# Taking both softmax maxima of a differential-attention unit in one VectorE instruction

### What is the reference?

```python
s = einsum('bqhmd,bkhmd->bhmqk', qb, kf) * DIFF_SCALE + rel_bias_for(rel_bias, n)[None, :, None]
s = where(n >= 0, s, -inf)
a = softmax(s, axis=-1)                  # over the keys, for each of the two maps m
p = a[:, :, 0] - lam * a[:, :, 1]
out = einsum('bhqk,bkhe->bqhe', p, vf)
```

### What does the change do?

One `tensor_reduce` over a 3-dimensional view of `pS` writes the maxima of both maps, after the scores of both; before, each map had its own instruction, behind its own scores. Both exponentials wait for that one instruction. In the short units the two maps of a unit now lie in neighbouring banks (0 and 1, or 2 and 3), where they were two banks apart; the long units keep their places.

```diff
@@ s_at
                 if tail(u):
                     return L * m
-                return 1024 * m + (512 * (u % 2) if small(u) else 0)
+                return 1024 * (u % 2) + 512 * m if small(u) else 1024 * m
@@ ScalarE
                 def expo(u, m):
                     nk = keys(units[u][0])
-                    act.wait_ge(max_done, 2 * u + (2 if tail(u) else m + 1))
+                    act.wait_ge(max_done, u + 1)
@@ VectorE
                 def maxima(u):
                     nk = keys(units[u][0])
-                    for m in range(2):
-                        dve.wait_ge(scores_done, 2 * u + (2 if tail(u) else m + 1))
-                        dve.tensor_reduce(sm[:, u % 2, m:m + 1], pS[:, s_at(u, m):s_at(u, m) + nk], AX.X, ALU.max,
-                                          negate=True).then_inc(max_done, 1)
+                    step = s_at(u, 1) - s_at(u, 0)
+                    both = pS[:, s_at(u, 0):s_at(u, 0) + 2 * step].rearrange("p (m x) -> p m x", m=2)
+                    dve.wait_ge(scores_done, 2 * u + 2)
+                    dve.tensor_reduce(sm[:, u % 2, 0:2], both[:, :, 0:nk], AX.X, ALU.max,
+                                      negate=True).then_inc(max_done, 1)
```

### What did one profiled run look like?

One profiled execution on the slowest core, in us unless ns is written; L12 is line 12 of the kernel. 1 busy time (PEld: TensorE's weight loads), 2 busy tenths in 40 slices (PEclk: granted clock), 3 DMA queues, 4 the chain that ended last, 5 costly groups with the idle time before them and its releaser, 6 DMA issues. The chain is left out here.

```text
span 1140.7 us, 23645 instructions
## 1 busy us (share of the span) xinstructions
PE 949.7 (83%) x8207; PEld 745.4 (65%) x8207; DVE 580.2 (51%) x985; ACT 462.1 (41%) x1251; POOL 278.2 (24%) x436
## 2 busy tenths in 40 slices
PE   4898899887999988798889993467777798856998
PEld 3897699555676555566666783356666677535886
DVE  4777552554455343445554424466688884345221
ACT  4744342322233332323434342456678763214100
POOL 1010300223332321233222203564564621000000
PEclk9999999999999989899999997577899999867999
DMA  7456933889899777899889625411212200007231
GB/s 216 140 167 194 363 105 92 293 315 346 285 314 350 258 256 236 287 330 333 308 289 316 228 77 160 149 43 52 70 52 56 59 24 10 1 8 245 91 111 51
DMA packets 139315, 207.56 MB, mean 182 GB/s; under 512 B 21314, under 2 KB 83388, under 8 KB 139196
## 3 DMA queue, kind: packets, MB, share of 16 engines
q1 hardware_dynamic: 118300, 138.39, 37.4%
q0 software_dynamic: 20832, 67.60, 17.3%
q10 hardware_dynamic: 64, 0.07, 0.0%
HBM read 181.54 MB, written 24.45 MB: 181 GB/s over the span
## 5 line engine op out<-in xcount | busy, mean ns | idle before, releaser
L553 POOL DMA_DIRECT2D vraw<-in_cache_v x256 | 137.3, 536 | 513.7 <-PE po L919 436.5
L823 PE MATMUL pz<-wh,xTh 128*128 128x256 f32 (+1 forms) x576 | 174.8, 303 | 3.6 <-DVE wl L1014 3.6
L1097 DVE STREAM_TRANSPOSE kx<-kraw 128x2048 f32<-128x2048 f32 x64 | 147.6, 2307 | 45.5 <-DMA kraw<-in_cache_k 44.6
L823 PE MATMUL pz<-wh,xTl 128*128 128x256 f32 (+1 forms) x576 | 165.0, 286 | 0.0
L823 PE MATMUL pz<-wl,xTh 128*128 128x256 f32 (+1 forms) x576 | 164.8, 286 | 0.0
L823 PEld LDWEIGHTS pz<-wh,xTh 128*128 128x128 f32 (+1 forms) x576 | 108.6, 189 | 36.4 <-issue 23.9
L823 PEld LDWEIGHTS pz<-wh,xTl 128*128 128x128 f32 (+1 forms) x576 | 109.0, 189 | 0.0
L823 PEld LDWEIGHTS pz<-wl,xTh 128*128 128x128 f32 (+1 forms) x576 | 108.6, 188 | 0.0
L819 PE MATMUL pz<-xTh,wh 128*128 128x384 f32 (+1 forms) x288 | 101.1, 351 | 0.0
L1674 PE MATMUL pS<-ks,qs 128*128 128x512 f32 (+5 forms) x288 | 79.6, 430 | 20.6 <-DVE bl L2179 19.3
L819 PE MATMUL pz<-xTh,wl 128*128 128x384 f32 (+1 forms) x288 | 95.0, 330 | 0.0
(11 more groups left out here) (230 smaller groups left out, 1861.2 us busy)
## 6 DMA issues: line engine op xcount, KB each, us to landing
kraw<-in_cache_k SPq DMA_DIRECT2D x256, 256.0 KB, 5.5
vraw<-in_cache_v POOLq DMA_DIRECT2D x256, 256.0 KB, 5.3
wraw<-in_w_in SPq DMA_DIRECT2D x112, 128.0 KB, 5.5
out<-nat SPq DMA_DIRECT2D x32, 128.0 KB, 3.4
wraw_o<-in_w_out SPq DMA_DIRECT2D x8, 512.0 KB, 5.0
vraw<-in_x_prompt SPq DMA_DIRECT2D x7, 512.0 KB, 4.0
xr<-in_x_prompt SPq DMA_DIRECT2D x7, 512.0 KB, 3.6
out<-xr SPq DMA_DIRECT2D x7, 512.0 KB, 2.6
```

Source lines behind the costliest of these rows:

```text
L553: pool.dma_start(vraw[:, t % VR, n, :], page_rows(cache_v, page)).then_inc(v_in[t % VR], 16)
L823: ins = pe.matmul(z[0:r, 0:CB], a[:, k, P * x:P * x + r], b[:, w, :], start=(n == 0), stop=(n == 3 * KT - 1))
L1097: dve.transpose(kx[:, GRP * g:GRP * g + GRP, :].rearrange("p n x -> p (n x)"), kraw[:, t % KR, :, :].rearrange("p n x -> p (n x)")).then_i ...
```

### How fast was the old version?

| | before |
|---|---|
| median of 3 runs | 1144.68 us (1138.29 to 1147.85) |
| profiled execution, its time / its span | 1142.4 us / 1140.7 us |
| PE (TensorE) busy | 949.7 us, 83% |
| DVE (VectorE) busy | 580.2 us, 51% |
| ACT (ScalarE) busy | 462.1 us, 41% |
| DVE, the maxima (L2026), 66 instructions | 48.5 us, mean 768 ns |
| attention stage, 700 to 1040 us: PE / DVE / ACT busy of 340 us | 240.1 / 216.5 / 189.2 us |

### What was predicted before the run?

The prediction took the attention loop as bound by exponentials that follow the turned map's copy, hardly by the maxima. Some 10 us added in 16 long units, a quarter absorbed, gave 1144.7 + 7.5 = 1152 us, 8 in 10 between 1143 and 1160.

### What happened to the run time?

The kernel now needs 1.0% more time.

The kernel takes 1156.49 us (median of 20 runs, 1149.71 to 1166.09) against 1143.58 us (median of 20 runs) before: ratio 1.0103, 95% interval 1.0084 to 1.0123, or +11.8 us (9.6 to 14.1). The profiled execution has a span of 1153.5 us.

What follows compares the result with a forecast made beforehand.

Steps and rivals of the forecast that it cites:

- Where the time is bound: Attention loop: the first exponential follows the copy of the turned map; ScalarE waited for the maxima only 3 times, 25.8 us.
- the fixed part of single reduces: VectorE's maxima: about 0.15 us fixed per reduce, 5 us over 33 units, nearly all off the path.
- What is added per unit: Long attention units: first exponential waits for both maps' scores and maxima, starting about 1.2 us later at 1024 keys.
- The eight units of 640 and 768 keys: Shorter long attention units: about 0.3 us lost in each of eight, from 0.2 us at 640 keys.
- The absorption: Attention loop: a quarter of some 10 us is absorbed where recurrence steps hold the loop anyway.
- The sum: Attention stage: eight units at about 1.0 us and eight at about 0.3 give some 10 us, a quarter absorbed.
- The carry to the end: After attention: what is lost reaches the end, because the output projection's weights arrive only after this stage; 1152 us.
- The rival: Most long units: the turned map's copy keeps gating, VectorE's 5 us saving reaches the end, 1140 us; no chance given.

### Why the time came out as it did

The main cause: in the long units (640 to 1024 keys) the first exponential no longer overlaps the second map's scores and maximum. It waits for one instruction that starts only when both maps are written and then takes both, 2.29 us at 1024 keys, while the copy of the turned map, which the exponential used to follow at once, is done 1.0 us after that instruction starts. ScalarE idles up to 1.3 us per long unit, 11.4 us in the 16 of them, where it idled 0.1 us before. Since ScalarE's exponentials, VectorE's combining and TensorE's turning form one loop, most of each gap moves all that follows. The first exponentials fall behind by 11.7 us from the last short unit to the last unit of 1024 keys; the measured difference is 11.8 us (ratio 1.0103, interval 1.0084 to 1.0123), and the spans of the two profiled executions lie 12.8 us apart. With the long units' two instructions put back, and the change left in the short units, the kernel took 1146.35 us against 1143.87 before and 1156.49 with the whole change.

The forecast was 1152 us, 7.5 us more than the 1144.7 of three runs before, within 1143 to 1160; measured were 1156.49, in the range. It gave 0.70 to a change within 1% and 0.26 to a slower kernel; at 1.0103 the ratio lies at that border, and its interval reaches to both sides. Point by point:

- Where the time is bound: the forecast held that the exponentials follow the copy of the turned map and hardly ever wait for the maxima, so that a shorter VectorE gains nothing. Right. VectorE was busy 2.8 us less with the maxima, not the 5 us that the forecast took from the fixed part of single reduces, and the short units, which got only that gain, show none of it: after minus before moves from -0.83 us at the second unit to -0.68 at the last short one. The Trainium skill says in Perfetto Trace Analysis, Optimizing Scalar/DVE Operations, that grouping can help if the engine is saturated, and that where it isn't but causes bubbles elsewhere, breaking up instructions may let work complete sooner. The traces agree: VectorE was busy 51% of the span (64% of the attention stage), and the grouping made the bubbles.
- What is added per unit: the forecast took the new start as the second map's scores plus one 2.2 us instruction and got about 1.2 us at 1024 keys, 1.0 us on average over the eight units of 896 and 1024. Right in size: those eight lost 8.0 us, 4.40 of it at 1024, and idled 8.5. The path is only half of it. VectorE waited for the scores in 8 of the 16 long units; in the others, two of the four of 1024 keys among them, its own earlier work held it longer than the scores, and the second map's maximum in front of the exponential made the gap alone (1.01 us in each of these two). That both paths come out near 1 us at 1024 keys is luck for the forecast.
- The eight units of 640 and 768 keys: the forecast gave them 0.3 us each, 2.4 in all, from a look at 640 keys alone. About right in sum, and only by the mean: ScalarE idled 0.9 us in the four of 640 keys and 2.0 in the four of 768, where both maxima take 1.76 us and outlast the path over the turned copy in every unit. Start times moved otherwise, 0.13 and 3.57 us, for two reasons beside the change. TensorE's granted clock was 0.50 from 866 to 869 us after and 1.00 before (below), which delayed the next copy of a turned map by 0.95 us. And a collision of VectorE with GpSimd (below) adds up to 0.75 us at 768 keys and takes up to 0.48 us away at 640.
- The absorption: the forecast took a quarter of the sum off, 2.5 us, for units in which the recurrence's steps hold the loop anyway. There is such absorption, of about 2 us. Counted as steps of the start time, the first exponentials of the long units fall back by 12.4 us; at five places, three of them ScalarE's wait for the recurrence's output, 2.0 us come back. In a unit of 768 keys that wait is 0.25 us before and gone after:

```profile
863.34 0.60 ACT L1949 ACTIVATE og<-gA 128x512 f32<-128x512 f32 x1 [0.25 <-PE gA L1760]
```

```profile
863.03 0.60 ACT L1949 ACTIVATE og<-gA 128x512 f32<-128x512 f32 x1
```

- The sum: this is where the forecast was too small. Before the cut it had 10.4 us (8 and 2.4), where the steps came to 12.4; and in the profiled execution some 1.3 us net came from the clock, the collision and smaller moves, for which the forecast had no row. With the 2.0 us that came back, that makes 11.7 us where the forecast had 7.5. Whether the clock and the collision fall as they did in every run after the change isn't shown.
- The carry to the end: that what is lost stays lost, because the output projection's weights arrive after the attention. Right. From 990 to 1040 us the DMA share was 0.28 before and 0.05 after, so the transfers moved back with the attention, and the 10.9 us by which the last unit is late stand in the end time.
- The rival, that the copy keeps gating and VectorE's saving reaches the end at 1140 us, holds in the short units, but for one wait of 0.18 us, and in one unit of 640 keys. In the other 15 long units the maxima gate, and no part of VectorE's saving reached the end.

Beyond the forecast, the experiments show that the two new waits don't cost a sum. With only the wait for both maps' scores the kernel was 1.002 times the time before (0.999 to 1.0049), with only the wait for both maxima 1.0075 (1.0047 to 1.0103), and with both, still as two instructions, 1.017 (1.0125 to 1.0215). The late start alone fits into the slack, since TensorE turns the previous map behind the same scores: in one 1024-key unit VectorE then started 0.88 us late and ScalarE idled 0.23 us. With the second maximum in front of the exponential the slack is used up, and a late start counts nearly in full: in that unit VectorE started 1.06 us late, and 0.49 us of idle time became 1.36. The idle time before the first exponentials of the long units says the same without the spread of the runs: 0.6 us with the one wait, 6.5 with the other, 12.7 with both.

Left open: why the kernel with the change in the short units alone is still 1.0032 (1.0006 to 1.0057) of the time before, although its last attention unit starts its exponentials within 0.3 us of before; and why the four runs with both waits came to 1.017, against 1.0103 for the change, although ScalarE idles only 1.3 us more there (12.7 against 11.4).

### What carries over to other kernels?

Merging two small instructions also merges their waits: the first consumer then starts behind the last producer. Before merging, read what the consumer waited for; if it wasn't this engine, there is nothing to gain, and the loss per pass is the merged end minus the release that gated it before, taken at each size. The merged start is the later of the last producer and the engine's own earlier work. Where two new waits share one slack, cost them together, not one by one.

### What did the hardware show beside this?

A second reduce behind a first costs little in elapsed time. Each 128x1024 reduce shows 1.22 us, but a pair in a row took 2.36 us, and the one instruction over both took 2.29 us:

```profile
L2026 DVE TENSOR_REDUCE sm<-pS 128x1 f32<-128x1024 f32 x8 | 9.5, 1221 | 0.3 <-PE pS L1674 0.2
```

```profile
L2027 DVE TENSOR_REDUCE sm<-pS 128x2 f32<-128x2048 f32 x4 | 9.2, 2292 | 2.6 <-PE pS L1674 2.6
```

So 0.07 us per merged pair is all there was to save, not the 0.15 us that the single durations suggest; instructions in a row overlap in the records. The view over two maps of `pS` ran at the same rate per column as a single map: from 512 to 2048 columns in all it went from 0.69 to 2.29 us, and a single map from 256 to 1024 columns from 0.42 to 1.22 us, 1.04 and 1.05 ns per column.

VectorE's `scalar_tensor_tensor` of one element per partition in `combine` took 0.22 us as a rule, but up to 1.0 us at some places where GpSimd ran beside it. In the kernel before, VectorE and then GpSimd:

```profile
915.21 0.98 DVE L2039 SCALAR_TENSOR_TENSOR sm<-sm,lam 128x1 f32<-128x1 f32 x1
```

```profile
914.89 1.28 POOL L1565 TENSOR_TENSOR mixT<-mixT,gdT 128x512 f32<-128x512 f32 x1 [3.21 <-ACTq L1914]
```

It ended at 916.19, just behind GpSimd's 916.17. After the change a unit of 768 keys has it that hadn't (0.97 us at 884.58, GpSimd ending at 885.52), and one of 640 keys has half of it (0.52 us, 1.00 us before). So up to 0.75 us of the difference at 768 keys is this, and up to 0.48 us is missing from that at 640; one 896-key unit has it in both kernels. The Trainium skill, SBUF — State Buffer, SBUF: two separate sides, says that a VectorE operation with two SBUF inputs and a GpSimd operation that reads SBUF exclude each other for a whole instruction; these two records agree.

TensorE's granted clock fell from 1.00 (2.4 GHz) to 0.50 (1.2 GHz) for short stretches of the long units, and not at the same places in each execution. Before and after, from 866 to 869 us (behind the length the busy us and number of PE, PEld, DVE, ACT and POOL, then the granted clock):

```profile
866.00:869.00 3.00, 2.97 (x18) 2.69 (x18) 1.99 (x6) 2.97 (x13) 0.08 (x1) 1.00 0.24 59
```

```profile
866.00:869.00 3.00, 3.00 (x10) 2.43 (x10) 0.86 (x4) 2.94 (x15) 0.00 (x0) 0.50 0.37 94
```

The same four products of the recurrence took 1.03 us before and 1.91 us after:

```profile
866.35 1.03 PE L1780 MATMUL gA<-vg,kd 128*128 128x256 f32 x4
```

```profile
866.11 1.91 PE L1780 MATMUL gA<-vg,kd 128*128 128x256 f32 x4
```

In the 10 us up to 866 us after the change, the clock was 1.00 and TensorE was busy 6.3 us. The kernel before has such a stretch from 911 to 914 us; in the 10 us up to it the clock was 1.00 and TensorE was busy 8.1 us. So a difference of a microsecond between two profiled executions is read with the granted clock beside it.
